# A third Strassen chunk in every up block, and two low parts made by accumulating DMA, in a two-layer transformer trunk

**Profiler page.** How to read it: one execution, slowest core, us unless ns; L and a number is a source line. 1 busy time by engine, 2 the same in 40 slices (tenths; PEclk the granted TensorE clock), 3 DMA queues, 4 the chain that set the end, 5 groups by cost and what they waited for, 6 DMA issues and landing times.

```text
span 2556.6 us, 33557 instructions
## 1 busy us (share of the span) xinstructions
PE 2533.2 (99%) x11993; PEld 2124.0 (83%) x11993; DVE 1744.8 (68%) x1880; ACT 1298.6 (51%) x1405; POOL 45.8 (2%) x46
## 2 busy tenths in 40 slices
PE   7999999999999999999999999999999999999999
PEld 6888888888888888888888888888888888887887
DVE  6566566898888964455655555556698888896443
ACT  5455555665666553335434343434566566555432
POOL 2000000000000000000000000000000000000000
PEclk9999999999999999999999999999999999999999
DMA  8545554646464565556565665553464645556553
GB/s 269 166 156 180 164 199 146 225 164 230 148 230 165 204 219 188 194 171 199 164 180 156 182 181 168 175 188 134 156 238 148 229 164 208 186 182 230 189 190 114
DMA packets 323819, 471.62 MB, mean 184 GB/s; under 512 B 14400, under 2 KB 211216, under 8 KB 312352
## 3 DMA queue, kind: packets, MB, share of 16 engines
q1 hardware_dynamic: 322048, 465.62, 55.1%
q0 software_dynamic: 1456, 4.89, 0.6%
q10 hardware_dynamic: 240, 0.10, 0.0%
HBM read 468.44 MB, written 3.68 MB: 185 GB/s over the span
## 4 chain that ended last, share of the span: by engine, by line
PE 94%; DVE 4%; ACT 1%; issue 1%; DMA 1%; SPq 0%; DVEq 0%; ACTq 0%
PE psum L1485 12%; PE psum L1487 12%; PE psum L1486 12%; PE psum L1590 11%; PE psum L1592 11%; PE psum L1591 11%; PE psum L1655 6%; PE psum L1657 6%; PE psum L1656 6%; DVE w_lo L959 1%; PE psum L1625 1%; PE psum L1749 1%; PE psum L1461 0%; DVE w_lo L949 0%; PE psum L1713 0%
## 5 line engine op out<-in xcount | busy, mean ns | idle before, releaser
L949 DVE TENSOR_TENSOR w_lo<-w_raw,w_hi 128x2048 fp32r<-128x2048 f32 (+1 forms) x278 | 603.5, 2183 | 402.0 <-ACT w_hi L564 401.5
L564 ACT ACTIVATE w_hi<-w_raw 128x2048 fp32r<-128x2048 f32 (+1 forms) x278 | 499.4, 1813 | 296.3 <-PE psum L1657 256.4
L1485 PE MATMUL psum<-w_hi,xT 128*128 128x512 f32 (+1 forms) x1536 | 580.8, 378 | 5.8 <-DVE w_lo L949 3.0
L1487 PE MATMUL psum<-w_hi,xT 128*128 128x512 f32 (+1 forms) x1536 | 572.1, 372 | 0.0
L1486 PE MATMUL psum<-w_lo,xT 128*128 128x512 f32 (+1 forms) x1536 | 571.4, 372 | 0.0
L959 DVE TENSOR_TENSOR w_lo<-w_raw,w_hi 128x2048 fp32r<-128x2048 f32 (+1 forms) x222 | 478.4, 2181 | 80.6 <-ACT w_hi L575 80.5
L575 ACT ACTIVATE w_hi<-w_raw 128x2048 fp32r<-128x2048 f32 (+1 forms) x222 | 406.6, 1834 | 233.7 <-PE psum L1592 134.0
L1590 PE MATMUL psum<-w_hi,xT 128*128 128x512 f32 x1188 | 464.4, 391 | 0.0
L1592 PE MATMUL psum<-w_hi,xT 128*128 128x512 f32 x1188 | 462.5, 389 | 0.0
L1591 PE MATMUL psum<-w_lo,xT 128*128 128x512 f32 x1188 | 462.2, 389 | 0.0
L1485 PEld LDWEIGHTS psum<-w_hi,xT 128*128 128x128 f32 x1536 | 290.0, 189 | 55.7 <-DVE w_lo L949 3.2
(11 more groups left out here) (170 smaller groups left out, 1844.2 us busy)
## 6 DMA issues: line engine op xcount, KB each, us to landing
w_raw<-in_f_w_up SPq DMA_DIRECT2D x352, 512.0 KB, 4.9
w_raw<-in_f_w_down SPq DMA_DIRECT2D x88, 1024.0 KB, 4.9
w_raw<-in_a_w_qkv SPq DMA_DIRECT2D x96, 512.0 KB, 4.4
w_raw<-in_b_w_qkv SPq DMA_DIRECT2D x192, 256.0 KB, 3.6
w_raw<-in_b_w_qkv SPq DMA_DIRECT2D x96, 512.0 KB, 5.6
w_raw<-in_a_w_o SPq DMA_DIRECT2D x16, 1024.0 KB, 5.4
w_raw<-in_b_w_o SPq DMA_DIRECT2D x16, 1024.0 KB, 5.5
resid<-in_x SPq DMA_DIRECT2D x4, 512.0 KB, 11.2
```

Of the source, the lines that this page charges most:

```text
L564: nc.scalar.activation(w_hi[:, slot, 0:width], w_raw[:, slot, 0:width], ACT.Copy).then_inc(hi_ready, 1)
L949: nc.vector.tensor_tensor(w_lo[:, slot, 0:width], w_raw[:, slot, 0:width], w_hi[:, slot, 0:width], ALU.subtract).then_inc(lo_ready, 1)
L1485: pe.matmul(o, xh, hi, start=(first and i == 0), stop=False)
L1487: ins = pe.matmul(o, xl, hi, start=False, stop=(last and i == len(blocks) - 1))
```

**Starting point.**

| what | value |
|---|---|
| median time of the runs | 2558.36 us |
| time of the profiled execution | 2558.39 us |
| its span in the trace | 2556.6 us |
| TensorE busy | 2533.2 us (99%) |
| VectorE busy | 1744.8 us (68%) |
| ScalarE busy | 1298.6 us (51%) |
| GpSimd busy | 45.8 us (2%) |
| DMA, mean rate over the span | 184 GB/s |
| the chain that ended last | TensorE 94%, VectorE 4%, ScalarE 1%, issue 1%, DMA 1% |

**Task.**

```python
D_MODEL = 2048; SEQ = 256; DEPTH = 2; D_FF = 5632

def conv_ffn(h, w_up, conv_w, conv_b, w_down):
    u = h @ w_up
    u = causal_depthwise_conv(u, conv_w) + conv_b      # width 3 over the positions
    gate, val = jnp.split(u, 2, axis=-1)
    return (jax.nn.silu(gate) * val) @ w_down

def reference(x, ...):
    h = x
    for i in range(DEPTH):
        y = rmsnorm(h, ln_mix[i])
        h = h + (diff_attention(y, ...) if i % 2 == 0 else dilated_attention(y, ...))
        h = h + conv_ffn(rmsnorm(h, ln_ffn[i]), f_w_up[i], f_conv_w[i], f_conv_b[i], f_w_down[i])
    return h
```

**Patch.** Chunk 5 joins chunks 4 and 6 in Strassen's scheme, so that a block has 11 ring entries in place of 10, in a new order. For the plain chunks 1 and 2 (not in the first block of a layer) VectorE no longer makes the low part: ScalarE writes the chunk a second time, negated and in the rounded type, into `w_lo`, and GpSimd issues a DMA that adds `w_raw` to it in SBUF. The loops over blocks now run four blocks to a turn, with two blocks ahead of them and one behind. VectorE's order within a block changes: the sums for "sum" entries are spread out, the first split of the next block comes after `combine` and no longer before it, and the gate's product moves to the block's end.

```diff
-ENTRIES = (("std", 0), ("std", 1), ("std", 2), ("std", 3), ("one", 4), ("std", 5), ("sum", 4), ("one", 6), ("sum", 6),
-           ("std", 7))
-FAST = (4, 6)
-BY_DMA = ()
+ENTRIES = (("std", 0), ("std", 1), ("std", 2), ("one", 4), ("std", 3), ("sum", 4), ("one", 5), ("sum", 5), ("one", 6),
+           ("sum", 6), ("std", 7))
+FAST = (4, 5, 6)
+ONES, SUMS = ([e for e, (what, j) in enumerate(ENTRIES) if what == k] for k in ("one", "sum"))
+BY_DMA = (1, 2)
...
 def by_dma(c):
-    return up_entry(c) in BY_DMA
+    return up_entry(c) in BY_DMA and all(not first <= c < first + UP for first in UP0)
...
 # GpSimd
+            def up(layer):
+                for c in range(UP0[layer], DN0[layer]):
+                    if by_dma(c):
+                        pool.wait_ge(lo_negated, dma_lows(c))
+                        pool.dma_start(w_lo[:, c % SLOTS, :], w_raw[:, c % SLOTS, :],
+                                       accum_op=ALU.add).then_inc(lo_added[up_entry(c)], 16)
...
 # ScalarE, up_block, not the first
+                    split_up(c + 3, turn)
                     scale_u(layer, tg - 1)
-                    split_up(c + 3, turn)
+                    if not is_turn(t, 1):
+                        act.wait_ge(h_ready, tg - 1)
                     conv_init(layer, 1 - odd, 0, t - 1, tg - 1)
                     conv_init(layer, 1 - odd, 1, t - 1, tg - 1)
-                    split_up(c + 4, turn)
                     silu(tg - 1)
...
 # VectorE, up_block, not the first
                     split_up(c + 3, turn)
-                    add_weights(c + 4, c + 6, turn)
+                    add_weights(c + ONES[0], c + SUMS[0], turn)
                     taps(layer, 1 - odd, 0, t - 1, tg - 1)
                     taps(layer, 1 - odd, 1, t - 1, tg - 1)
-                    split_up(c + 4, turn)
-                    gated(t - 1, tg - 1)
-                split_up(c + 5, turn)
-                add_weights(c + 7, c + 8, turn)
...
-                for e in range(7, UP + 1):
+                for e in range(4, UP):
                     split_up(c + e, turn)
-                combine(c + 8, turn, layer, odd, tg)
+                    if e == 4:
+                        add_weights(c + ONES[1], c + SUMS[1], turn)
+                    if e == 7:
+                        add_weights(c + ONES[2], c + SUMS[2], turn)
...
+                combine(c + SUMS[-1], turn, layer, odd, tg)
+                split_up(c + UP, turn)
                 split_up(c + UP + 1, turn)
                 split_up(c + UP + 2, turn)
                 sum_u(c + UP - 1, turn, layer, odd, tg)
+                if not first:
+                    gated(t - 1, tg - 1)
...
 # TensorE, up_block
-                    if e == 4 and not first:
+                    if e == ONES[0] and not first:
                         pe.wait_ge(val_taps, tg)
```

More of the change, by code:

```diff
@@ L78 @@
 END = DN0[1] + DOWN
-assert all(x % SLOTS == 0 for x in (A_HEAD, 2 * B_HEAD, 2 * UP, DOWN))
+assert all(x % SLOTS == 0 for x in (A_HEAD, 2 * B_HEAD, 4 * UP, DOWN))
 def up_entry(c):
@@ L132, in sums @@
     return sum(kind(i) == "sum" for i in range(c + 1))
-TURN = 2 * UP
-TURN_LOWS, TURN_DMA, TURN_SUMS = lows(UP0[0] + TURN) - lows(UP0[0]), 2 * len(BY_DMA), 2 * len(FAST)
+TURN_BLOCKS, BEFORE = 4, 2
+TURN = TURN_BLOCKS * UP
+TURN_LOWS, TURN_SUMS = lows(UP0[0] + BEFORE * UP + TURN) - lows(UP0[0] + BEFORE * UP), TURN_BLOCKS * len(FAST)
 def turn_loads(c):
@@ L283, in trunk @@
         x_f32 = part(11264, 2 * len(FAST), SEQ)
-        mix_f32 = part(12288, 4, len(FAST), P)
+        mix_f32 = part(12800, 4, len(FAST), P)
         c_gate = part(13312, 4, SEQ)
@@ L393, in raw_read @@
             if by_dma(c):
-                engine.wait_ge(lo_added[up_entry(c)], 16 * dma_lows(c, up_entry(c)) + turn * 32)
+                engine.wait_ge(lo_added[up_entry(c)], 16 * dma_lows(c, up_entry(c)) + turn * (16 * TURN_BLOCKS))
             else:
@@ L467, in load_ffn @@
                 c = UP0[layer]
[L468 to L471, removed]
+                for i in range(BEFORE):
+                    load_up_block(layer, c + i * UP, i)
+                with sp.Fori(0, 2) as turn:
+                    for i in range(BEFORE, TURN_BLOCKS + BEFORE):
+                        load_up_block(layer, c + i * UP, turn * TURN_BLOCKS + i, turn)
+                load_up_block(layer, c + (UP_BLOCKS - 1) * UP, UP_BLOCKS - 1)
                 c = DN0[layer]
@@ L529, in _ @@
             nc.gpsimd.tensor_tensor(a_bias, a_bias, t_mask.to_broadcast([P, H, SEQ]), ALU.add).then_inc(a_bias_ready, 1)
-            pool.wait_ge(r_add, 8)
-            pool.dma_start(b_mask, masks[:, 1:KINDS, :]).then_inc(b_mask_in, 16)
-            pool.wait_ge(b_mask_in, 16)
             def b_head(h):
@@ L549, in b_head @@
                 nc.gpsimd.tensor_copy(b_v, b_raw[:, :, 256:512]).then_inc(b_vheld, 1)
+            def up(layer):
[4 more added lines that the diff above has]
+                                       accum_op=ALU.add).then_inc(lo_added[up_entry(c)], 16)
+            up(0)
+            pool.wait_ge(r_add, 8)
+            pool.dma_start(b_mask, masks[:, 1:KINDS, :]).then_inc(b_mask_in, 16)
+            pool.wait_ge(b_mask_in, 16)
             for h in range(H):
                 b_head(h)
+            up(1)
         @block.scalar
@@ L780, in up_block @@
                     split_up(c + 3, turn)
+                    mix_high(layer)
                     begin(n, G_FFN + KB * layer, 1, 2)
-                    mix_high(layer)
-                    split_up(c + 4, turn)
                     act.wait_ge(r_rstd, 2 * layer + 2)
                 else:
+                    split_up(c + 3, turn)
                     scale_u(layer, tg - 1)
-                    split_up(c + 3, turn)
+                    if not is_turn(t, 1):
+                        act.wait_ge(h_ready, tg - 1)
                     conv_init(layer, 1 - odd, 0, t - 1, tg - 1)
                     conv_init(layer, 1 - odd, 1, t - 1, tg - 1)
-                    split_up(c + 4, turn)
                     silu(tg - 1)
-                split_up(c + 5, turn)
[L793 to L799, removed]
-                for e in range(7, UP + 1):
+                for e in range(4, UP + 1):
                     split_up(c + e, turn)
-                take_p1(c + 7, turn, layer, odd, tg)
+                    if last and e in (5, 8):
+                        chunk_used(act, c + e - 4)
+                        split_h(layer, e // 6)
+                take_p1(c + ONES[-1], turn, layer, odd, tg)
                 split_up(c + UP + 1, turn)
-                if not first:
-                    act.wait_ge(h_ready, tg)
                 split_up(c + UP + 2, turn)
@@ L816, in down @@
                 split(c + 1 + LEAD)
+                act.wait_ge(h_ready, UP_BLOCKS * (layer + 1) - 1)
                 conv_init(layer, 0, 0, UP_BLOCKS - 1, UP_BLOCKS * (layer + 1) - 1)
@@ L843, in ffn @@
                 g = UP_BLOCKS * layer
[L844 to L848, removed]
-                    up_block(layer, n, c + i * UP, i % 2, i, g + i)
+                for i in range(BEFORE):
+                    up_block(layer, n, c + i * UP, i % 2, i, g + i)
+                with act.Fori(0, 2) as t:
+                    for i in range(BEFORE, TURN_BLOCKS + BEFORE):
+                        up_block(layer, n, c + i * UP, i % 2, t * TURN_BLOCKS + i, t * TURN_BLOCKS + (g + i), t)
+                i = UP_BLOCKS - 1
+                up_block(layer, n, c + i * UP, i % 2, i, g + i)
                 down(layer, DN0[layer], n + 1)
@@ L1246, in up_block @@
                     split_up(c + 3, turn)
+                    mix_low(layer)
                     begin(n, G_FFN + KB * layer, 1)
-                    mix_low(layer)
-                    add_weights(c + 4, c + 6, turn)
-                    split_up(c + 4, turn)
+                    add_weights(c + ONES[0], c + SUMS[0], turn)
                 else:
                     split_up(c + 3, turn)
-                    add_weights(c + 4, c + 6, turn)
+                    add_weights(c + ONES[0], c + SUMS[0], turn)
                     taps(layer, 1 - odd, 0, t - 1, tg - 1)
                     taps(layer, 1 - odd, 1, t - 1, tg - 1)
-                    split_up(c + 4, turn)
-                    gated(t - 1, tg - 1)
-                split_up(c + 5, turn)
-                add_weights(c + 7, c + 8, turn)
[L1260 to L1265, removed]
-                    split_up(c + e, turn)
-                combine(c + 8, turn, layer, odd, tg)
+                for e in range(4, UP):
+                    split_up(c + e, turn)
+                    if e == 4:
+                        add_weights(c + ONES[1], c + SUMS[1], turn)
+                    if e == 7:
+                        add_weights(c + ONES[2], c + SUMS[2], turn)
+                    if last and e in (5, 8):
+                        split_h(layer, e // 6)
+                combine(c + SUMS[-1], turn, layer, odd, tg)
+                split_up(c + UP, turn)
```

(22 more changed lines are left out.)

**Effect.** New time over old: 1.0102, so slower.

The changed kernel is slower: 2586.01 us, median of four runs (2579.10 to 2591.05), against 2559.16 us of the kernel before in the same comparison. The ratio is 1.0102, with a 95% interval of 1.0088 to 1.0116. The profiled execution took 2588.5 us and has a span of 2586.4 us, 29.8 us more than before.

What follows compares the result with a forecast made beforehand. TensorE was taken to set the time in the up blocks: removing three matmuls in each of 22 blocks saves 15.0 us, giving 2543.4 us; with 2 to 3 us allowed for the tighter order, 2546 us, range 2540 to 2576 us.

Steps and rivals of the forecast that it cites:

- What the matmuls save: Up blocks: a third Strassen chunk removes three matmuls, 0.68 us a block, 15.0 us in 22 blocks.
- From its issue to its use some 10 us: Accumulating DMA in up blocks: estimated room of about two plain chunks of matmuls, against 9.3 us for a 1024 KB transfer.
- A wait of 2 us in each of 20 blocks: Up blocks: if the accumulation needs 12 us, TensorE waits 2 us in each of 20 blocks, giving 2583 us.
- A way to a slower kernel: Up blocks: late accumulating DMA, strongest way to the other side, 2583 us; chance of slower overall 0.24.
- The 2 to 3 us allowed for tight order: Up blocks: combining and next block's first split must fit beside the last chunk's 5.4 us; 2 to 3 us lost in all.
- 15.0 us saved: All 22 up blocks: removed matmuls shorten TensorE's path by 15.0 us, to 2543.4 us if the engines behind keep up.

**Why the prediction was wrong.**

The main cause of the slowdown is the pair of accumulating DMAs in each up block after a layer's first. With an eighth of their columns added, and nothing else changed, the ratio fell from 1.0102 to 1.0035, some 17 of the 26 us that these ratios tell of, and TensorE's waits for them (13.5 us in ten of the 20 blocks) vanished. Without any it was worse (1.0165), because VectorE then became the limit.

- **What the matmuls save was right.** Three matmuls fewer per block were priced at 0.68 us. Undisturbed blocks went from 43.93 to 43.28 us, a saving of 0.65 us.
- **"From its issue to its use some 10 us" was the step that failed, in what it left out.** The forecast of 2546 us put the wait for the accumulating DMA at nothing, because one transfer of 9.3 us fits into some 10 us. The room is in truth longer, about 12.5 us (use about 17.8 us after VectorE begins to combine the block before, issue 5.3 us after that in an undisturbed block). But each block has two such transfers, issued 3.6 us apart on one queue, beside the loads of the weights. The first landed in 8.0 us, the second in 11.1 to 13.6 us, and in late blocks it was issued as late as 7.05 us. With the first cut to an eighth, the second took 10.6 us in the median, nineteen of 20 periods were at 43.3 us, and the ratio was 1.0027. The loss is ahead of the second's first packet, which starts 5.0 us after the issue in the median (4.5 us with the first cut, when only loads stand ahead) where a first DMA's starts after 1.4 us.
- **A wait of 2 us in each of 20 blocks, the prediction's price if the landing came late, was not right either.** Ten of the 20 blocks waited, 0.4 to 1.8 us each, and ran at 44.3 to 45.9 us; nine ran at 43.25 to 43.37 us and one at 43.72. The average over all 20 is 44.24 us: the change lost 19 us in these blocks against 43.28 us in each, 13.5 us of it in these waits. The landing also frees a slot for a load, and that load stands at the head of a chain of loads, sums and splits that ends at the next accumulating DMA. A delay can pass to the next block in this way, but late issues (6.0 to 7.2 us in four of 20 blocks) were there with both DMAs narrowed too, without a late landing; how far one late landing makes the next is open.
- **A way to a slower kernel was named, this wait in 20 blocks with 2583 us, and given a chance of 0.24.** The measured 2586 us is close to it, but that is in part luck: of the 40 us between the forecast of 2546 us and the result, only 19 us came from these blocks. The rest was in stages that the prediction did not look at.
- **The first block of a layer** cost 5.7 and 7.0 us instead of saving 0.7. It has no accumulating DMA, a third set of sums, and TensorE reaches the first Strassen entry one plain chunk (5.4 us) sooner. VectorE is then busy almost without a pause and TensorE idle for 5.6 us, followed by 6.8 us at a granted clock of 0.50, 1.2 GHz. Another order alone only moved the wait (4.2 us at a later entry, ratio 1.0099). With the sums there cut to an eighth of their columns, one split sooner and the root later, the stretch took 28.3 and 27.7 us for 33.5 and 34.6, without the half clock.
- **The end of a layer's up blocks** cost 3.2 us in each layer. One split moved behind the combining puts off the plain sums, and TensorE waits 3.3 us for them, followed by 3.4 us at half clock; before, it waited at most 1.5 us. With the sums put ahead of two splits, 4 us of the 6.4 us came back. The 2 to 3 us allowed for tight order were meant for the combining and first split in every block; there the order costs nothing.
- **3.3 us of the 29.8 us in the profiled executions lie before the change acts**, in a stretch at half clock in layer 0's attention. They are not shown to be the change's. The kernel also sets half the scratch size for GpSimd's DMAs (`dynamic_dma_scratch_size` 4096 for 8192) and loads one mask later; no run put these back. The mask's stage, layer 1's attention, kept its 687.8 us, and with that scratch size and both DMAs narrowed the blocks ran at 43.3 us; what it does to whole DMAs is open.

With all three losses taken away the ratio was 0.9963, where 15.0 us saved would be 0.9941. Of what is missing, 3.8 us of the profiled execution lie in the stretch to the end of layer 0's attention, with its half clock, and 2.2 us behind the last combinings, so that nothing large is left unexplained. That kernel leaves out work, and is no measure of what a mended one would reach.

**What to carry to other kernels.**

Work moved from a busy engine to a DMA trades throughput for latency. Ask what the landing releases: where it also frees a buffer, compare the whole way round from one issue to the next (43.76 us here) with the period of the engine that is to set the time (43.28 us). Price every transfer behind the one queued before it and behind the loads that are issued ahead of it. And price the first and last turns of a loop by themselves: here they lost 5.7 to 7.0 us and 3.2 us a layer, and a wait there can be paid twice, as the 5.6 us idle that were followed by 6.8 us at half clock.

**What the runs showed of the hardware.**

An accumulating DMA costs the DMA engines more per byte. Its 40 transfers raised the queue's share of the engines from 0.6% to 9.2% for 41.9 MB, 5.3 us of all 16 engines per MB (8.6% of 2586.4 us over 41.9); the loads take 3.0 us per MB (54.6% over 465.62 MB). A packet of 8 KB took 629 ns in the median, one of a plain load 309 ns. (The accumulating ones go from SBUF to SBUF, the loads from HBM; what the addition alone costs is not told apart.) The Trainium skill, "DMA: Bandwidth & Descriptors", section "Queues, rings and completion order", says that a DMA engine takes turns between its queues. The trace agrees once both queues are under way: from 562.5 to 567.5 us of the changed kernel 117 packets of the accumulating DMA's queue stand beside 114 of the loads'. At the start it shows no turns: with only the second DMA whole, loads issued just before it had the engines to themselves for most of the 4.5 us (median) until its first packet.

A short idle time of TensorE was followed by half the clock in some executions and not in others. Both kernels wait about 3 us for VectorE in layer 0's attention, where they have the same code. Two windows of before, then of after; the columns are the window in us, its length, the busy time with the number of instructions of TensorE, its weight loads, VectorE, ScalarE and GpSimd, then TensorE's granted clock, the DMA share and GB/s:

```profile
55.00:60.00 5.00, 2.03 (x12) 1.52 (x10) 5.00 (x3) 2.69 (x3) 1.22 (x1) 1.00 0.49 153
60.00:65.00 5.00, 5.00 (x25) 4.19 (x24) 3.83 (x3) 0.00 (x0) 0.00 (x0) 1.00 0.63 201
```

```profile
55.00:60.00 5.00, 2.03 (x12) 1.61 (x10) 5.00 (x3) 3.07 (x3) 1.65 (x1) 0.82 0.47 151
60.00:65.00 5.00, 5.00 (x14) 3.89 (x13) 4.25 (x3) 0.00 (x0) 0.00 (x0) 0.50 0.68 210
```

TensorE is idle for the same 3 us, and in the second execution it then makes 14 matmuls in 5 us in place of 25. The Trainium skill, "TensorE: Matmul & The Clock Gate", section "What's actually happening", lists 1.2 GHz for the engine after idle time; that agrees with the second execution. Four of the eight profiled executions show half clock here; why these and not the others is left open. Shorter waits were followed by it too: with the last block's order changed, waits of 1.8 and 2.2 us for the second DMA had 3.4 us at half clock behind them, and these two blocks took 46.95 and 47.45 us. Left open is also one period of 44.8 us in layer 1, seen at the same block with both narrow DMAs and with one.
